# An encoder layer with routed experts: order of the last loads, position of a down product, and a shorter closing section on TensorE

## What was changed

The input parts of the first late tile are loaded ahead of the shared gate and up weights, and `ln2_g` and `ln2_b` ahead of the parts of the second and third late tiles; before they came last. These two tiles' parts still follow directly on each other. The 12 row tiles are loaded in plain order, and the first eight no longer wait for `gx_made`. In step `LATE0` the down product of the last routed step stands behind the first quarter of the gate and up products and not behind the second, and its first half waits for the down weights piece by piece. The last down product writes to banks 2, 3 and 0, 1, which are free earlier. TensorE scales three tiles (8, 9, 10) and not four; tile 7 goes to VectorE. The offset's two parts lie in the two halves of the 128 partitions, so that one product adds both. Statistics 2 stand ahead of the `Silu` of step `LATE0 + 1` and statistics 3 and 4 behind it; statistics 5, 6, 7 stand ahead of the last `Silu`; VectorE's outputs are moved to match.

```diff
-        Z_ORDER = (0, 1, 2, 3, 4, 6, 7, 5, 8, 9, 10, 11)
+        Z_ORDER = tuple(range(TILES))
-        Z_PE = (7, 8, 9, 10)
+        Z_PE = (8, 9, 10)
...
-        b_hi, b_lo = (gu1[1][:, D * c:D * c + D] for c in range(2))
-        ident_r = gu1[1][:, 2 * D:2 * D + P]
+        b_two = gu1[1][:, 0:D]
+        both = gu1[1][:, 2 * D:2 * D + P]
...
+        LAST_DOWN = (bank[2:4], bank[0:2])
+        Z_BANKS = (bank[4:6], bank[6:8], bank[2:4])
...
+            sp.wait_ge(S["gx_made"], EARLY + 2)
+            load_late(0)
             for half in range(2):
                 wait("wg_lo", (more * 2 + 4) * KD + (KD // 2 + KD // 2 * half))
                 load_raw_gu(ws_gate, ws_up, half)
-            sp.wait_ge(S["gx_made"], EARLY + 2)
-            load_late(0)
             load_d(more * 2 + 3)
+            wait("wg_lo", (more * 2 + 6) * KD)
+            sp.dma_start(ln2g, ln2_g.partition_broadcast(P)).then_inc(S["ln2_loaded"], 16)
+            sp.dma_start(ln2b, ln2_b.partition_broadcast(P)).then_inc(S["ln2_loaded"], 16)
             wait("gx_made", more * 2 + (EARLY + 4))
             load_late(1)
             load_late(2)
             wait("wd_lo", more * 8 + 20)
             load_raw_d(ws_down)
-            wait("wg_lo", (more * 2 + 6) * KD)
-            sp.dma_start(ln2g, ln2_g.partition_broadcast(P)).then_inc(S["ln2_loaded"], 16)
-            sp.dma_start(ln2b, ln2_b.partition_broadcast(P)).then_inc(S["ln2_loaded"], 16)
             for half in range(2):
                 wait("y_st0" if half == 0 else "y_st1", more * 32 + 64)
-            wait("gx_made", more * 2 + (EARLY + 5))
             for t in Z_ORDER:
+                if t == 2 * EARLY + 2:
+                    wait("gx_made", more * 2 + (EARLY + 5))
                 sp.dma_start(base[:, t, :], acc_t[t]).then_inc(S[f"rows_ld{t}"], 16)
...
                 def first_late(f):
-                    if f == 1:
+                    if f == 0:
                         for half in range(2):
-                            ddn(q - 1, 1 - s, half, n - 1)
+                            ddn(q - 1, 1 - s, half, n - 1, half == 0)
...
             def offsets(n):
...
                 for c in range(2):
-                    for part in (b_hi, b_lo):
-                        nc.tensor.matmul(bank[2 * n + c][:], ident_r, part[:, 512 * c:512 * c + 512],
-                                         start=part is b_hi, stop=False)
+                    nc.tensor.matmul(Z_BANKS[n][c][:], both, b_two[:, 512 * c:512 * c + 512],
+                                     start=True, stop=False)
...
 # ScalarE, in a step
                 if n == LATE0 + 1:
...
                     z_stats(1)
+                    z_stats(2)
                 if last:
-                    for t in (3, 4, 6, 7):
+                    for t in (5, 6, 7):
                         z_stats(t)
                 act.wait_ge(S["gate_made"], q + 1)
                 nc.scalar.activation(hidden(sg[:, s, :], n), hidden(bank[0][:], n), ACT.Silu).then_inc(S["sg_ready"], 1)
                 if n == LATE0 + 1:
-                    z_stats(2)
+                    z_stats(3)
+                    z_stats(4)
...
 # VectorE, in a step
                 if last:
-                    for t in (2, 3, 4):
-                        z_out(t)
+                    z_out(4)
+                    z_out(5)
...
                     z_out(0)
+                    z_out(1)
+                    z_out(2)
                 gated(q, s, n)
+                if n == LATE0 + 1:
+                    z_out(3)
                 if last:
                     z_centre_half(6, 0)
-                if n == LATE0 + 1:
-                    z_out(1)
...
 # VectorE, behind the steps
             z_centre_half(6, 1)
             z_scale_half(6, 0)
+            z_scale_half(6, 1).then_inc(S["fin_ready"], 1)
             add_shared(end - 1, EARLY + LATE - 2, 1)
-            z_scale_half(6, 1).then_inc(S["fin_ready"], 1)
-            add_shared(end, EARLY + LATE - 1, 0)
-            z_centre(7)
+            z_out(7)
+            z_centre(8)
+            add_shared(end, EARLY + LATE - 1, 0)
             add_shared(end, EARLY + LATE - 1, 1)
-            z_out(5)
-            z_centre(8)
             z_centre(9)
             z_centre(10)
             z_out(TILES - 1)
```

More of the change, by code:

```diff
@@ L860, in load_gu, with load_late @@
                     load_raw_gu(w_gate[e], w_up[e], half)
+            def load_late(n):
+                for part in range(2):
+                    sp.dma_start(plain(xg_of(LATE0 + n)[part][:]), t_d[n, part]).then_inc(S[f"late_ld{n}"], 16)
             with sp.Fori(0, more * 2 + 3) as j:
@@ L869, in _ @@
                 load_raw_gu(ws_gate, ws_up, half)
-            def load_late(n):
-                for part in range(2):
-                    sp.dma_start(plain(xg_of(LATE0 + n)[part][:]), t_d[n, part]).then_inc(S[f"late_ld{n}"], 16)
-            sp.wait_ge(S["gx_made"], EARLY + 2)
-            load_late(0)
             load_d(more * 2 + 3)
+            wait("wg_lo", (more * 2 + 6) * KD)
+            sp.dma_start(ln2g, ln2_g.partition_broadcast(P)).then_inc(S["ln2_loaded"], 16)
+            sp.dma_start(ln2b, ln2_b.partition_broadcast(P)).then_inc(S["ln2_loaded"], 16)
             wait("gx_made", more * 2 + (EARLY + 4))
@@ L1254, in dgu, with ddn @@
                         after(f)
-            def ddn(q, s, half, n):
+            def ddn(q, s, half, n, by_parts=False, banks=None):
                 if half == 0:
                     pe.wait_ge(S["h_lo"], q + 1)
-                    if n == 0 or EARLY <= n <= LATE0:
+                    if (n == 0 or EARLY <= n <= LATE0) and not by_parts:
                         pe.wait_ge(S["wd_lo"], 4 if n == 0 else (q - (EARLY - 2)) * 4)
-                if n > 0:
+                if banks is not None:
+                    pe.wait_ge(S["hx_made"], q + 1)
+                elif n > 0:
                     pe.wait_ge(S["y_read0" if half == 0 else "y_read1"], q)
@@ L1266, in ddn @@
                 rows = half_rows(n, half)
+                o = bank[4 + 2 * half:6 + 2 * half] if banks is None else banks
                 for k in range(2):
                     for c in range(2):
+                        if by_parts:
+                            pe.wait_ge(S["wd_lo"], (q - (EARLY - 1)) * 4 + (2 * k + c + 1))
                         a, b = s * 512 + k * 256 + half * P, k * D + 512 * c
-                        last = three(bank[4 + 2 * half + c][0:rows, :], h_hi[:, a:a + rows], h_lo[:, a:a + rows],
+                        last = three(o[c][0:rows, :], h_hi[:, a:a + rows], h_lo[:, a:a + rows],
                                      wd_hi[:, b:b + 512], wd_lo[:, b:b + 512], k == 0, k == 1)
@@ L1382, in _ @@
             for half in range(2):
-                ddn(end, LATE % 2, half, LATE0 + LATE - 1)
+                ddn(end, LATE % 2, half, LATE0 + LATE - 1, False, LAST_DOWN[half])
             def offsets(n):
@@ L1388, in offsets @@
                     pe.wait_ge(S["b_ready"], 1)
-                if n >= 2:
-                    pe.wait_ge(S[f"y_read{n - 2}"], end + 1)
+                pe.wait_ge(S["y_read1" if n == 1 else "y_read0"], end + 1 if n == 2 else end)
                 for c in range(2):
-                    for part in (b_hi, b_lo):
-                        nc.tensor.matmul(bank[2 * n + c][:], ident_r, part[:, 512 * c:512 * c + 512],
-                                         start=part is b_hi, stop=False)
+                    nc.tensor.matmul(Z_BANKS[n][c][:], both, b_two[:, 512 * c:512 * c + 512],
+                                     start=True, stop=False)
             def scaled_rows(n, t):
@@ L1400, in scaled_rows @@
                 for c in range(2):
-                    nc.tensor.matmul(bank[2 * n + c][:], zdiag[:, n, :], base[:, t, 512 * c:512 * c + 512],
+                    nc.tensor.matmul(Z_BANKS[n][c][:], zdiag[:, n, :], base[:, t, 512 * c:512 * c + 512],
                                             start=False, stop=True).then_inc(S["z_summed"], 1)
@@ L1407, in _ @@
             offsets(2)
-            offsets(3)
             for n in range(1, len(Z_PE)):
@@ L1783, in d_step @@
                     act.wait_ge(S["ln2_loaded"], 32)
-                    copy(ident_r, ident)
-                    copy(b_hi, ln2b).then_inc(S["b_split"], 1)
+                    for h in range(2):
+                        own = slice(HD * h, HD * h + HD)
+                        copy(both[own, :].rearrange("p (a c) -> p a c", a=2),
+                             ident[own, own].unsqueeze(1).to_broadcast([HD, 2, HD]))
+                    copy(b_two, ln2b).then_inc(S["b_split"], 1)
                 if soon:
@@ L1871, in rows_out @@
                     act.wait_ge(S["z_summed"], 2 * n + c + 1)
-                    last = copy(base[:, t, 512 * c:512 * c + 512], bank[2 * n + c][:])
+                    last = copy(base[:, t, 512 * c:512 * c + 512], Z_BANKS[n][c][:])
                 last.then_inc(S["fin_act"], 1)
@@ L1875, in rows_out @@
```

(14 more changed lines are left out.)

## The program it belongs to

```python
h = silu(einsum('nd,edf->nef', xt, w_gate)) * einsum('nd,edf->nef', xt, w_up)
y = einsum('nef,efd->nd', h * gates[..., None], w_down)
shared = (silu(xt @ ws_gate) * (xt @ ws_up)) @ ws_down
x = layer_norm(DEEPNORM_ALPHA * x + (y + shared), ln2_g, ln2_b)   # all in float32
```

## Baseline

| | us |
|---|---|
| median of three runs | 1216.82 |
| the three runs | 1216.77 to 1220.33 |
| profiled execution: its time / its span | 1218.3 / 1216.4 |
| busy: PE / PEld / DVE / ACT / POOL | 1200.7 / 1077.8 / 724.8 / 591.5 / 218.7 |
| granted TensorE clock, mean | 0.997 |

### Profiler output for the unedited kernel

The page is one execution under the profiler, slowest core; times in us unless marked ns, Lnnn a source line. Parts: engine busy times, 40 slices in busy tenths (PEclk is TensorE's granted clock), DMA queues, the critical chain, the costliest instruction groups (busy, mean ns, idle before and its releaser), DMA issues.

```text
span 1216.4 us, 22118 instructions
## 1 busy us (share of the span) xinstructions
PE 1200.7 (99%) x8040; PEld 1077.8 (89%) x8040; DVE 724.8 (60%) x1796; ACT 591.5 (49%) x1463; POOL 218.7 (18%) x276
## 2 busy tenths in 40 slices
PE   9999999999999999999899999999999999999998
PEld 9998888888888888888778888899989999999895
DVE  3222455655565556555767878668856556656358
ACT  4332344544454445444552434244556756766556
POOL 1121001200120012001211122000224423432223
PEclk9999999999999999999989999999999999999999
DMA  9787674365436643667745333493899999999994
GB/s 274 225 302 227 155 196 101 79 165 136 101 80 153 149 101 79 156 164 217 259 140 220 124 122 125 162 360 124 265 335 286 286 287 264 282 295 272 350 311 188
DMA packets 164676, 246.93 MB, mean 203 GB/s; under 512 B 41536, under 2 KB 111424, under 8 KB 163776
## 3 DMA queue, kind: packets, MB, share of 16 engines
q1 hardware_dynamic: 149408, 190.72, 51.5%
q0 software_dynamic: 11776, 41.95, 14.0%
q10 hardware_dynamic: 3408, 13.16, 2.7%
HBM read 150.59 MB, written 65.31 MB: 177 GB/s over the span
## 4 chain that ended last, share of the span: by engine, by line
PE 71%; issue 13%; DVE 5%; DMA 5%; POOL 3%; ACT 1%; POOLq 1%; ACTq 0%; SPq 0%; DVEq 0%
PE bank L916 15%; PE bank L918 15%; PE bank L917 15%; PE bank L1049 9%; PE bank L1036 5%; PE bank L1027 4%; PE bank L1028 3%; PE bank L910 3%; DMA raw_gu<-in_w_up 2%; DMA acc_scratch<-slab,dstc 1%; POOL c_work L2527 1%; DVE w_gu_lo L2180 1%; DVE c_work L2073 1%; DVE c_work L2071 1%; POOL Q L2554 1%
## 5 line engine op out<-in xcount | busy, mean ns | idle before, releaser
L1523 ACT ACTIVATE b_work<-b_work 128x256 f32<-128x256 f32 (+3 forms) x288 | 148.1, 514 | 232.6 <-DVE b_work L1976 232.5
L916 PE MATMUL bank<-xgT_hi,w_gu_hi 128*128 128x224 f32 (+1 forms) x704 | 195.8, 278 | 0.9 <-DVE xgT_lo L2031 0.5
L918 PE MATMUL bank<-xgT_hi,w_gu_lo 128*128 128x224 f32 (+1 forms) x704 | 194.8, 277 | 0.0
L917 PE MATMUL bank<-xgT_lo,w_gu_hi 128*128 128x224 f32 (+1 forms) x704 | 194.7, 277 | 0.0
L1985 DVE COPY b_work<-bank 128x256 f32<-128x256 f32 (+2 forms) x256 | 112.7, 440 | 117.3 <-PE bank L1036 116.3
L916 PEld LDWEIGHTS bank<-xgT_hi,w_gu_hi 128*128 128x128 f32 x704 | 135.0, 192 | 3.2 <-DVE xgT_lo L2031 1.4
L917 PEld LDWEIGHTS bank<-xgT_lo,w_gu_hi 128*128 128x128 f32 x704 | 135.0, 192 | 0.7
L918 PEld LDWEIGHTS bank<-xgT_hi,w_gu_lo 128*128 128x128 f32 x704 | 135.0, 192 | 0.0
L2554 POOL CAST Q<-Q 128x512 fp32r<-128x512 f32 x48 | 53.4, 1143 | 431.5 <-DVE w_k_lo L1915 225.8
L1036 PE MATMUL bank<-keep,b_work 128*128 128x128 f32 x608 | 114.7, 274 | 3.1 <-ACT b_work L1523 3.1
L1036 PEld LDWEIGHTS bank<-keep,b_work 128*128 128x128 f32 x608 | 79.4, 139 | 36.4 <-ACT b_work L1523 7.8
(11 more groups left out here) (247 smaller groups left out, 2831.6 us busy)
## 6 DMA issues: line engine op xcount, KB each, us to landing
raw_gu<-in_w_gate SPq DMA_DIRECT2D x32, 512.0 KB, 8.8
raw_gu<-in_w_up SPq DMA_DIRECT2D x32, 512.0 KB, 9.6
raw_d<-in_w_down SPq DMA_DIRECT2D x16, 1024.0 KB, 9.7
Q<-stage_hi SPq DMA_DIRECT2D x96, 128.0 KB, 2.4
Q<-stage_lo SPq DMA_DIRECT2D x96, 128.0 KB, 2.4
o_scratch<-b_work SPq DMA_DIRECT2D x36, 264.0 KB, 3.3
wo_scratch<-a_work POOLq DMA_DIRECT2D x16, 512.0 KB, 4.6
w_o<-wo_scratch SPq DMA_DIRECT2D x16, 512.0 KB, 5.8
```

What stands on the lines that cost most here:

```text
L916: nc.tensor.matmul(o, w_hi, x_hi, start=first, stop=False)
L917: nc.tensor.matmul(o, w_hi, x_lo, start=False, stop=False)
L918: return nc.tensor.matmul(o, w_lo, x_hi, start=False, stop=last)
L1523: nc.scalar.activation(prob[:, u % 2, 0:n], prob[:, u % 2, 0:n], ACT.Exp, scale=-1.0, bias=o[:, HD:HD + 1], accum_out=o[:, HD + 1:HD + 2])\
```

## Forecast, written ahead of the run

It took TensorE as busy almost without a gap, with VectorE's closing chain ending nearly together with its scaling; 1216.8 + 3 = 1219.8, less a little for a slightly earlier store, gave 1219.3 us, range 1213.0 to 1223.0.

## Timing with the edit

New time over old: 1.0076, so slower.

The changed kernel takes 1226.37 us, median of five runs (1225.39 to 1227.90), against 1216.82 before: the ratio is 1.0076, interval 1.0064 to 1.0087, so 9.6 us slower by the medians. The profiled execution took 1226.44 us, its span 1224.6.

The account below looks back on a forecast made before the run.

Parts of the forecast that it names:

- The bytes are the same, so the stores should land at about the same time, at most a microsecond sooner.: Late row loads: transfer engines full before the stores, bytes unchanged, so stores land at most a microsecond sooner.
- TensorE's closing section shorter by about 4.6 us, but VectorE gains nothing.: Closing section: TensorE's 16 offset and 16 scaling records fall to 6 and 12; VectorE gets a 1.3 us second pass.
- About 3 us for the second statistic ahead of the Silu and statistic 5 ahead of the last one.: Late steps on ScalarE: added statistics delay Silu and the last hidden rows; VectorE ends about 3 us later.
- TensorE's part: Second late step: with two statistics ahead, Silu starts near 1179.8 and TensorE stands about 3 us.
- The down product's earlier place helps little.: Late steps: moving the down product earlier gains little, since the rows wait for the store before.
- The other side, stores 6 us earlier and 1213.5 us.: Earlier loads drain the transfer engines, stores land 6 us earlier, Silu not late: 1213.5 us; faster by over 0.3%: 0.15.

## Looking back

### Why the prediction was wrong

The forecast was 1219.3 us with a range up to 1223.0; the kernel takes 1226.37. A slowdown of 2.5 us was forecast, for the statistics' order alone, and 9.6 us came. The main cause of the slowdown is no single wait: three changes of order inside the in-order programs of ScalarE and SyncE cost together 8.5 of the 9.6 us by the medians (7.4 of 9.2 by the ratios). The load order and the closing section's order together cost 4.8 us (2.6 and 2.8 us when undone one at a time, neither clear of noise), and the statistics' order among the late steps 3.7 us (2.9 by the ratios). With all three undone, the kernel was 1.1 us above the kernel before (1.8 by the ratios).

Where the time lay is seen in one profiled execution of each; those with the same closing order agree within 0.2 us in the closing section. The late steps are counted from the issue of the last but one routed down weights to the start of TensorE's first closing product, the closing section from there to the end:

| | late steps, us | closing section, us |
|---|---|---|
| kernel before | 87.1 | 15.6 |
| changed kernel | 92.5 | 18.9 |
| changed, first late tile's load behind the shared weights again | 88.5 | 18.9 |
| changed, scale and offset loads behind the down weights again | 89.8 | 18.9 |
| changed, each scaling one statistic later | 91.2 | 17.1 |
| changed, first late tile's load moved back and each scaling later | 88.7 | 17.0 |
| the same, and the statistics' order among the late steps of before | 85.7 | 18.4 |
| kernel before, first late tile's load moved first | 86.4 | 15.6 |

- **"The bytes are the same, so the stores should land at about the same time, at most a microsecond sooner."** This step failed. The bytes were the same, but the transfer engines did not stay full: from 1139 to 1142 us their busy share was 0.15 where it had been 1.02. The first late tile's parts, ahead of the shared gate and up weights, made ScalarE wait 5.59 us for the second half of these. The loads of scale and offset wait for the split of these weights and now stood ahead of 4 MB of late tiles in SyncE's order, so the tiles went out 5.3 us later and ran beside an indirect store that took 13.90 us; with the scale and offset loads alone moved back it took 10.54 us, and no kernel whose queue was free had more than 12.65 us. The last indirect store came 3.9 us later, and the row tiles were issued at 1170.49 us and not at 1166.45. The late store also held a Silu of ScalarE behind it, and TensorE stood 1.59 us for that and 1.17 us for the split of the last routed down weights, where the kernel before has no wait. With the first tile's load moved back both waits were gone and the late steps were 4.0 us shorter (2.5 us between the two kernels with the scalings later). The forecast counted bytes and left out what the head of a queue waits for. That it takes the pair to hold the queue is shown: the first tile's early load alone, put into the kernel before, changed neither the issue of the tiles nor the time (ratio 1.0000, interval 0.9990 to 1.0009), and with the scale and offset loads alone moved back in the changed kernel the row tiles were issued 3.4 us earlier, measured from the load of the last but one routed down weights. What the pair cost in time is not clear of noise: 1224.42 us with these two loads moved back, and its interval overlaps with that of the change.
- **TensorE's closing section shorter by about 4.6 us, but VectorE gains nothing.** The first half held by count: 16 and 16 records became 12 and 6, busy 11.7 us before and 8.0 us after, so 3.7 us less. The second half was too kind: VectorE's last pieces began 8.5 us later, and the closing section as a whole became 3.3 us longer. With tile 7 gone from TensorE's list, ScalarE's sequence became statistic 8, scaling 8, statistic 9, scaling 9, where before each scaling was that of the tile one behind. Each scaling now waits for GpSimd's root of the statistic just made: 1.10, 2.45 and 2.12 us. Statistic 11 was late by that, and VectorE stood 3.71 us for the last root. The forecast's sum had no term for it. With each scaling put one statistic later, the changed kernel took 1223.59 us, and with the first tile's load moved back as well 1221.53; the closing section was 1.8 to 1.9 us shorter in both. That is less than the 5.67 us of the three waits, because ScalarE then waited longer for VectorE's additions (1.75 and 3.09 us, where it had been 0.25 and 0.53).
- **About 3 us for the second statistic ahead of the Silu and statistic 5 ahead of the last one.** This mechanism was right, and its size agrees within noise: 3.7 us by the medians, 2.9 us by the ratios. The traces put 3.0 us on the late steps, 1.4 of which came back in a longer closing section, where statistic 5 then stands. TensorE's part was put at 3 us and was 1.1 to 1.9 us in the traces of the kernels with this order. Part of that is that statistic 1 began 4.8 to 6.0 us behind the first issue of the row tiles there, where the trace that the forecast read had 7.2. The rest is not isolated; a part of it is the last gating on VectorE, behind the outputs of tiles 4 and 5: ScalarE's next copy waited 3.07 us for it, and 2.05 us with the order of before.
- **The down product's earlier place helps little.** It agrees with the traces: the rows' next copies on ScalarE waited for the store before in both kernels (7.39 us before, 9.44 after). That it can also harm was missed: while the shared weights came late, TensorE stood 1.17 us there for the split of the last routed down weights (1.39 us with the scale and offset loads moved back), and not at all where they came in time.
- **The other side, stores 6 us earlier and 1213.5 us.** Nothing of this came: counted from the load of the last but one routed down weights, the kernel before issued its row loads 52.7 us later, the changed one 57.3 us and no other less than 53.5 us.

What stays open: the shares of the load order and of the closing order taken singly, whose intervals overlap with that of the change; and the last 1.1 to 1.8 us. By the table they are the difference of late steps 1.4 us shorter and a closing section 2.8 us longer than before. VectorE's second pass for tile 7 (1.3 us) would fill a part of the latter, but the earlier down product, the other banks and the shorter list of TensorE were not run singly.

### What to carry to other kernels

Before a load is moved up, write down what its own wait hangs on and what stands behind it in the same queue: a transfer that waits at the head holds back everything behind it, although each transfer by itself is needed early. When a tile is taken out of an alternating pattern (make a statistic, use the one before), check that the lag of one survives, as a round trip to a slow helper engine of 1 to 2.5 us is otherwise paid at each tile. In an engine whose order is fixed, price a piece of work by what stands behind it: a statistic of 2.7 us ahead of a Silu that TensorE waits for is not free because the engine has idle time elsewhere.

### What the runs showed of the hardware

The issue of a transfer on SyncE's queue can itself take long: that of the second half of the shared gate weights took 6.64 us with the first late tile's 2 MB issued just before the weights, 2.27 us in the kernel before. All four kernels with these 2 MB ahead had 6.31 to 6.65 us, the four without 1.39 to 2.27 us. The like load of the first half, 2.4 us earlier, took 0.40 us. The Trainium skill, "DMA: Bandwidth & Descriptors", section "Issuing engines are not separate DMA queues", says that issuing from several engines saves only the sequencer's time for the issue, usually small beside the transfer. This case's trace agrees for most issues (0.33 to 1.57 us from 1095 to 1149 us in the changed kernel) and has one exception, 6.64 us ahead of a transfer that took 14.10 us.

SyncE's program stood at one wait while the transfer engines ran nearly dry (share 0.15 from 1139 to 1142 us). The Trainium skill, "Perfetto Trace Analysis", section "DMA Instruction — HWDGE (DVE, Sync)", puts the wait for a semaphore in the sequencer, ahead of the start that the profile reports. The trace agrees: the scale load's record is 0.34 us long at 1142.05, and nothing in its own row tells that it had been waiting; it is seen only from what ended just before, the last pieces of the split on VectorE at 1141.95.

The root on GpSimd is a one-column addition and a power. The addition took 0.18 to 1.26 us and the power 0.55 to 1.64 us in the changed kernel, so the round trip that ScalarE waited for varied from 1.10 to 2.45 us for the same work.
